# A two-layer hybrid decoder step: the sample's key search by counting, inside the first scan

## The chip, the cores and the metric

The kernel runs on one core of a Trainium2 chip. The metric is the device time of one execution in microseconds (us). Before the change it is 3625.36 us, the median of 3 runs (3624.02 to 3628.87).

The engines of the core work from queues of their own and meet through semaphores: TensorE (PE; PEld is its weight load), VectorE (DVE), ScalarE (ACT), GpSimd (POOL) and SyncE (SP, which here only starts transfers). An engine that waits on a semaphore stops everything queued behind it.

## The reference, cut to what matters

Two layers. Each takes 256 prompt tokens and 8 sample tokens (one for each of 8 sequences that have 2048 past positions in 16 pages of 128). A layer projects the tokens, runs a state-space scan and a sparse attention side by side, merges them and ends with a SwiGLU FFN. The part that the change is about picks, for each sample token, the 256 best of 2049 keys, and attends to these alone:

```
dots  = einsum('bthd,bsd->bths', q_idx, k_idx_all)            # 16 index heads, 2048 past keys + 1 new one
score = einsum('bth,bths->bts', w_idx, relu(dots)) * IDX_SCALE
top_val, top_idx = lax.top_k(score, 256)                      # a set: the softmax below does not ask for its order
k_sel, v_sel = gather_kv(top_idx)                             # through the page table
p = softmax(q . k_sel / sqrt(128));  o = p . v_sel
```

The prompt's attention does the same with 256 keys and its best 64. The scan is `h[t] = a * h[t-1] + b*u[t]` with complex `a`, for 64 groups of 64 states.

## The kernel before, in words

**Tiles.** Tokens lie along the free axis (T = 256 + 8 = 264), features along the 128 partitions. A *block* is 16 matmuls of 128x264 that make 128 output features from 2048 inputs; a *unit* is 8 of them, one 512 KB load into one of 4 ring slots. SP loads unit after unit and is released by `units`, the count of units done. `w_in` has 66 blocks (0 to 65) of 2 units; after it come 8 blocks of one unit for `w_glu`, 32 for `w_br`, then `w_out` and the FFN.

**Order.** Nothing schedules this kernel: each engine's list is written out by hand in the block of that engine, and the layer is a loop of 2 turns (`nc.Fori(0, DEPTH)`). PE's list is what the rest is laid around. It puts blocks of `w_in` between small matmuls of the side work, so that PE has something to do while others prepare the next step. In a layer, after the norm and blocks 0 to 17, PE's list is:

1. index dots and scores of the sample (`sample_dots`, `sample_scores`, chunks of 512 keys; L471, L483), the prompt's index dots (L497), blocks 18 to 25;
2. `s5_in(0)` (inputs of the first 16 state tiles), then blocks 26 to 37 while DVE does `scan(0)`;
3. 12 sums of squares for the norms of queries and keys (L543), with blocks 38 to 41 between them;
4. `s5_out(0)`, `s5_in(1)`, transposes of v, 12 rotations for rotary (L562), transposes of the new k and v;
5. blocks 42 to 53 while DVE does `scan(1)`;
6. the prompt's attention, 16 steps u (8 heads x 2 query blocks): `logits(u)`, `turn_probs(u-1)` (L590), `weigh(u-2)`, and one unit of blocks 54 to 62 behind each;
7. `s5_out(1)`, blocks 63 to 65, the GLU (waits for ACT's gelu, L925), 10 blocks of `w_br`;
8. the transposes of the selected positions (L628), the gathered keys turned and multiplied sequence by sequence (`turn_keys` L640, `sample_logits` L651) with 6 more blocks between, softmax, the weighted values (L686), the rest of `w_br`, `w_out`, FFN.

**The search.** `score` is one row for each sequence (8 partitions x 2056). A *round* of DVE (`best`) is MAX8 (L1157), FIND_INDEX8 (L1159) and MATCH_REPLACE8 (L1161) over that row: it finds 8 keys and strikes them out. 32 rounds find 256. They are spread over DVE's list: 5 before `scan(0)`, 2 in the norms, 4 before the rotations, 8 in the attention, 6 before the GLU, 3 in it, 4 in the first branch blocks. Then the positions are turned into rows of the paged cache (L1257 to L1268), which releases GpSimd's 32 indirect gathers (L1395); those also wait for `glu_done`, since their targets lie in buffers that are used until then.

**The scan.** `scan(half)` has 35 pieces: 15 `fma` steps over 16 chunks at once, 4 doubling steps across the chunks, 16 steps that carry the chunk ends back.

## Time and profile before

| | before |
|---|---|
| time, median of 3 | 3625.36 us |
| the profiled execution's own time | 3623.67 us |
| its span (first to last instruction) | 3621.9 us |
| PE busy | 3411.1 us (94%) |
| DVE busy | 1979.5 us (55%) |
| ACT busy | 924.4 us (26%) |
| POOL busy | 221.6 us (6%) |
| mean PE clock granted | 0.954 of full speed |
| moved by DMA | 530.57 MB, mean 146 GB/s |

The two layers are alike: layer 2 begins at 1816 us of the span and its FFN at 2840 us. In the page, busy time is that of single engines and overlaps; what sets the end is read from PE's waits, and from the granted clock in the stretches around them. Idle time of PE is worth its length; idle time of DVE or ACT is worth something only where PE waits for them.

### The profile page before, as it was taken

What the parts mean: (1) busy time and instruction counts of PE and PEld (TensorE: products, weight loads), DVE (VectorE), ACT (ScalarE), POOL (GpSimd) and SP (SyncE); (2) the same over time, 40 slices, a digit from 0 to 9 for tenths busy, and PEclk for the clock granted to TensorE, in tenths of its full rate; (3) what the DMA queues carried; (4) which work ended last, traced back from release to release, by engine and by line L of the source; (5) the groups of instructions that cost most, each with busy time, mean ns of one, the idle gap of its engine ahead of it and who ended that gap; (6) DMA issues with size and microseconds to landing.
All of it is one profiled execution on the core that took longest, in us unless ns stands there. A gap on an engine that the chain in (4) does not pass through costs nothing.

```text
span 3621.9 us, 55150 instructions
## 1 busy us (share of the span) xinstructions
PE 3411.1 (94%) x21178; PEld 3079.7 (85%) x21178; DVE 1979.5 (55%) x2954; ACT 924.4 (26%) x1354; POOL 221.6 (6%) x235
## 2 busy tenths in 40 slices
PE   7999797889999999999989997979899999999999
PEld 5778676778899999999977785867788999999998
DVE  2168897841245644555421698978311455445553
ACT  1011301100035533343311203021100454333332
POOL 5030000030000000000040200000300000000000
PEclk9989899987999999999999897999889999999999
DMA  5333232352455555555443331423524555555554
GB/s 187 130 111 122 70 123 97 119 182 73 141 172 184 178 187 169 180 180 191 140 168 121 111 133 53 140 92 124 168 87 139 180 183 180 187 167 180 179 193 138
DMA packets 142189, 530.57 MB, mean 146 GB/s; under 512 B 19296, under 2 KB 20576, under 8 KB 141312
## 3 DMA queue, kind: packets, MB, share of 16 engines
q1 hardware_dynamic: 132512, 502.83, 41.5%
q0 software_dynamic: 9216, 25.18, 2.2%
q8 instruction: 68, 1.11, 0.1%
q10 hardware_dynamic: 352, 1.11, 0.1%
q14 instruction: 41, 0.34, 0.0%
HBM read 524.00 MB, written 5.05 MB: 146 GB/s over the span
## 4 chain that ended last, share of the span: by engine, by line
PE 39%; DVE 8%; issue 1%; ACT 1%; POOL 1%; DMA 0%; ACTq 0%; DVEq 0%; SPq 0%
PE main L397 10%; PE main L735 7%; PE main L737 7%; PE main L736 7%; PE main L708 3%; DVE tmp L1102 2%; PE main L421 2%; PE side L686 1%; DVE arena L1110 1%; PE side L497 1%; DVE best_pos L1159 1%; DVE score L1161 1%; DVE top L1157 1%; DVE arena L1135 0%; DVE arena L1111 0%
## 5 line engine op out<-in xcount | busy, mean ns | idle before, releaser
L1308 DVE TENSOR_TENSOR w_ffn_low<-ring,w_ffn_high 128x1024 fp32r<-128x1024 f32 (+1 forms) x480 | 638.6, 1332 | 485.0 <-ACT w_ffn_high L952 484.5
L397 PE MATMUL main<-xn,ring 128*128 128x264 f32 x3648 | 837.5, 393 | 7.6 <-DVE xn L979 7.1
L397 PEld LDWEIGHTS main<-xn,ring 128*128 128x128 f32 x3648 | 706.4, 194 | 136.3 <-issue 11.3
L735 PE MATMUL main<-x_ffn_high,w_ffn_high 128*128 128x264 f32 x2816 | 799.0, 284 | 2.2 <-issue 2.2
L736 PE MATMUL main<-x_ffn_low,w_ffn_high 128*128 128x264 f32 x2816 | 797.7, 283 | 0.0
L737 PE MATMUL main<-x_ffn_high,w_ffn_low 128*128 128x264 f32 x2816 | 797.3, 283 | 0.0
L952 ACT ACTIVATE w_ffn_high<-ring 128x1024 fp32r<-128x1024 f32 (+1 forms) x480 | 549.0, 1144 | 725.5 <-PE main L737 714.4
L735 PEld LDWEIGHTS main<-x_ffn_high,w_ffn_high 128*128 128x128 f32 x2816 | 530.3, 188 | 3.0 <-issue 3.0
L736 PEld LDWEIGHTS main<-x_ffn_low,w_ffn_high 128*128 128x128 f32 x2816 | 530.7, 188 | 0.0
L737 PEld LDWEIGHTS main<-x_ffn_high,w_ffn_low 128*128 128x128 f32 x2816 | 527.8, 187 | 0.0
L735 PE MATMUL main<-hidden_high,w_ffn_high 128*128 128x264 f32 x1408 | 402.5, 286 | 9.1 <-DVE hidden_low L1332 9.1
L737 PE MATMUL main<-hidden_high,w_ffn_low 128*128 128x264 f32 x1408 | 401.3, 285 | 0.0
L736 PE MATMUL main<-hidden_low,w_ffn_high 128*128 128x264 f32 x1408 | 398.6, 283 | 0.0
L397 PE MATMUL main<-proj,ring 128*128 128x264 f32 x1280 | 306.1, 403 | 18.0 <-ACT proj L925 14.4
L397 PEld LDWEIGHTS main<-proj,ring 128*128 128x128 f32 x1280 | 253.8, 200 | 65.4 <-issue 19.8
L735 PEld LDWEIGHTS main<-hidden_high,w_ffn_high 128*128 128x128 f32 x1408 | 266.5, 189 | 10.0 <-issue 10.0
L736 PEld LDWEIGHTS main<-hidden_low,w_ffn_high 128*128 128x128 f32 x1408 | 266.6, 189 | 0.0
L737 PEld LDWEIGHTS main<-hidden_high,w_ffn_low 128*128 128x128 f32 x1408 | 266.2, 189 | 0.0
L708 PE MATMUL main<-xn,ring 128*128 128x264 f32 x1024 | 233.0, 386 | 2.0 <-DVE xn L1249 2.0
L708 PEld LDWEIGHTS main<-xn,ring 128*128 128x128 f32 x1024 | 194.4, 190 | 36.0 <-DVE xn L1249 2.8
L1157 DVE MAX8 top<-score 8x8 f32<-8x2056 f32 x64 | 146.4, 2287 | 7.8 <-ACT score L836 5.8
L1159 DVE FIND_INDEX8 best_pos<-top,score 8x8 uint32<-8x2056 f32 x64 | 146.0, 2281 | 0.0
(261 smaller groups left out, 2661.0 us busy)
## 6 DMA issues: line engine op xcount, KB each, us to landing
ring<-in_w_up SPq DMA_DIRECT2D x352, 512.0 KB, 3.2
ring<-in_w_in SPq DMA_DIRECT2D x264, 512.0 KB, 3.2
ring<-in_w_down SPq DMA_DIRECT2D x128, 704.0 KB, 4.1
ring<-in_w_br SPq DMA_DIRECT2D x64, 512.0 KB, 3.2
ring<-in_w_out SPq DMA_DIRECT2D x64, 512.0 KB, 3.2
ring<-in_w_glu SPq DMA_DIRECT2D x16, 512.0 KB, 3.2
x<-in_x SPq DMA_DIRECT2D x1, 2112.0 KB, 8.5
out_x<-x SPq DMA_DIRECT2D x1, 2112.0 KB, 6.4
```

What stands on the lines that cost most here:

```text
L397: m = mm(main[seq % 4][:, 0:T], ring[:, slot, k * P:(k + 1) * P], moving(kk), start=kk == 0, stop=kk == chunks * kts - 1)
L421: m = mm(main[first % 4][:, 0:T], ring[:, u % 4, k * P:(k + 1) * P], xn[:, 8 * c + k, :], start=c == 0 and k == 0, stop=c == 1 and k == 7)
L497: mm(side[u % 2][:, 0:(b + 1) * P], proj[r:r + ID, QI + h // 2, b * P:(b + 1) * P], proj[r:r + ID, KI, 0:(b + 1) * P], start=True, stop=Tr ...
L708: m = mm(main[seq % 4][:, 0:T], ring[:, slot, k * P:(k + 1) * P], xn[:, 8 * c + k, :], start=c == 0 and k == 0, stop=c == 1 and k == 7)
L735: mm(out, wfh[:, slot, w], high[:, kk, :], start=kk == 0, stop=False)
L736: mm(out, wfh[:, slot, w], low[:, kk, :], start=False, stop=False)
L737: m = mm(out, wfl[:, slot, w], high[:, kk, :], start=False, stop=kk == chunks * kts - 1)
L952: af(wfh[:, s, 0:cols], ring[:, s, 0:cols], ACT.Copy).then_inc(high_ready, 1)
L1102: return m, tt(m, prev, coef.unsqueeze(2).unsqueeze(3).to_broadcast([P, HALF, 2, n]), ALU.mult)
L1157: st.link(v.max(top8[0:NS, :], score[:]))
L1159: st.link(v.max_index(best_pos[:, 8 * i:8 * i + 8], top8[0:NS, :], score[:]))
L1308: tt(wfl[:, s, 0:cols], ring[:, s, 0:cols], wfh[:, s, 0:cols].bitcast(F32), ALU.subtract).then_inc(low_ready, 1)
```

## The change

**The search is replaced.** The scores are now laid out by page: partition 8p + b holds the 128 keys of page p of sequence b, and column 128 the new key (real in the last 8 partitions only). `wide_ws` is a strip of zeros with the weights of the 8 sequences in its middle columns; shifted by 8 for each page it makes `sample_scores` write page p's result into partitions 8p to 8p+7 and add zero elsewhere, all pages into one accumulation of `side[3]`. One copy of 128x129 takes it to `score`.

The 256th best value is then found by 31 halvings over the bits of a float. At each of 32 counts DVE compares 128x129 values with the trial and sums each row (`count_at`), PE sums over the partitions of a sequence with one 128x1 matmul against the constant `same_seq`, and DVE sets the next bit (`bisect`). Each count matmul stands on PE behind one unit of blocks 26 to 41; each `bisect` stands on DVE ahead of one of the first 32 pieces of `scan(0)`.

`pick` runs behind `scan(0)`: ties at the threshold are counted and cut, running counts give each chosen key its rank, PE spreads the ranks of each sequence over 128 partitions (6 matmuls of 390 or 260 columns), and DVE counts those below each rank, which gives the 256 rows to gather in `gix`. Blocks 42 and 43 stand between these steps on PE. The 32 rounds, the transposes L628 and the steps L1257 to L1272 are gone; the new key is always the last of the 256, so `hide` is made from one flag.

**The attention is moved.** Blocks 42 to 53 no longer stand ahead of it. It stands on PE right behind the rotations, with blocks 48 to 62 (30 units, 5 for every 3 steps u) between its steps, and on DVE inside `scan(1)`: `masked(u)` and `normed(u-1)` ahead of each second piece.

```diff
                 def attend_units(u):
+                    return u // 3 * 5 + u % 3 * 2
...
+                    def counting(i, s):
+                        seq = 26 + s
+                        pe.wait_ge(bank_free[seq % 4], seq // 4 + 1 + i)
+                        for c in range(2):
+                            ...
+                            m.then_inc(units, 1)
+                            pe.wait_ge(count_ready, i * 8 + (2 * s + c + 1))
+                            mm(side[0][:, 0:1], same_seq, n_over, start=True, stop=True).then_inc(total_ready, 1)
+                    pe.wait_ge(bu_copied, 32)
+                    with pe.Fori(0, 4) as i:
+                        for s in range(4):
+                            counting(i, s)
+                    pe.wait_ge(ties_counted, 1)
+                    mm(side[0][:, 1:2], same_seq, n_above, start=True, stop=True)
+                    mm(side[0][:, 2:3], before_seq, n_equal, start=True, stop=True).then_inc(ties_placed, 1)
+                    w_in_unit(42, 0)
+                    pe.wait_ge(picked, 1)
+                    mm(side[0][:, 3:4], before_seq, prefix[:, P:NK], start=True, stop=True)
+                    mm(side[0][0:NS, 4:5], is_seq, above[:, P:NK], start=True, stop=True).then_inc(picks_placed, 1)
+                    w_in_unit(42, 1)
+                    pe.wait_ge(per_seq_ready, 1)
...
                     for u in range(2 * NH + 2):
                         if u < 2 * NH:
                             logits(u)
+                        for j in range(attend_units(u), attend_units(u + 1)):
+                            w_in_unit(48 + j // 2, j % 2)
                         if 1 <= u <= 2 * NH:
                             turn_probs(u - 1)
                         if u >= 2:
                             weigh(u - 2)
-                        w_in_unit(54 + u // 2, u % 2)
...
+                    def count_at(values, bound):
+                        tsc(counted, values, bound, 0.0, ALU.is_ge, ALU.add, accum_out=n_over).then_inc(count_ready, 1)
+                    def bisect(n):
+                        if n >= 32:
+                            return
+                        dve.wait_ge(total_ready, n + 1)
+                        ...
+                            bit = 1 << (31 - n)
+                            st.link(tsc(refused, total, target, float(bit), ALU.is_lt, ALU.mult))
+                            st.link(stt(trial, refused, bit >> 1, trial, ALU.bitwise_or, ALU.bitwise_xor))
+                        if n < 31:
+                            count_at(signed, trial.bitcast(F32))
...
-                    best(5, 0)
                     dve.wait_ge(bu_copied, 32)
-                    scan(0)
+                    scan(0, bisect)
                     dve.wait_ge(hs_saved, 1)
                     dve.sem_inc(scan_done, 1)
+                    pick()
...
-                    scan(1)
+                    scan(1, attend)
...
-                    pe.wait_ge(sel_ready, 1)
-                    for h in range(2):
-                        m = nc.tensor.transpose(side[0][:, h * NS:(h + 1) * NS], sel[:, h * P:(h + 1) * P], ident[0:NS, 0:NS])
-                    m.then_inc(selt_ready, 1)
-                    pe.wait_ge(gix_ready, 1)
```

DVE's list at the start of `scan(0)`, before (two rounds' worth of the search, then the scan's first pieces; an `fma` piece is two products into `tmp` and three sums into `arena`):

```order
L1159 MAX_INDEX best_pos<-top,score 8x8
L1161 MATCH_REPLACE score<-top,score 8x2056
L1102 TENSOR_TENSOR tmp<-hs,apow 128x256 x2
L1110 TENSOR_TENSOR arena<-arena,tmp 128x32x8
L1111 TENSOR_TENSOR arena<-arena,tmp 128x16x8
L1112 TENSOR_TENSOR arena<-arena,tmp 128x16x8
L1102 TENSOR_TENSOR tmp<-arena,apow 128x512 x2
L1110 TENSOR_TENSOR arena<-arena,tmp 128x32x16
L1111 TENSOR_TENSOR arena<-arena,tmp 128x16x16
L1112 TENSOR_TENSOR arena<-arena,tmp 128x16x16
```

The same engine and place now (`cut` holds the one-column values of the search; the 129 scores of a partition lie in `proj`):

```order
L1199 TENSOR_TENSOR tmp<-arena,apow 128x512 x2
L1207 TENSOR_TENSOR arena<-arena,tmp 128x32x16
L1208 TENSOR_TENSOR arena<-arena,tmp 128x16x16
L1209 TENSOR_TENSOR arena<-arena,tmp 128x16x16
L1147 TENSOR_SCALAR cut<-side,cut 128x1
L1148 SCALAR_TENSOR_TENSOR cut<-cut 128x1
L1130 TENSOR_SCALAR proj,cut<-proj,cut 128x129
L1199 TENSOR_TENSOR tmp<-arena,apow 128x512 x2
L1207 TENSOR_TENSOR arena<-arena,tmp 128x32x16
L1208 TENSOR_TENSOR arena<-arena,tmp 128x16x16
L1209 TENSOR_TENSOR arena<-arena,tmp 128x16x16
```

Behind each of the first 32 pieces stand three instructions, two of one column and one of 129; the rounds ahead of the scan are gone.

PE's list from the last input matmuls of `scan(0)` to the norms' first sums of squares, before (blocks 26 to 37 in a loop of three turns):

```order
L517 MATMUL side<-proj,bbt 128x264 x32
L401 UNCONDITIONAL_BRANCH
L401 ISA
L392 ISA
L397 MATMUL main<-xn,ring 128x264 x32
L388 REGISTER_ALU
L392 REGISTER_ALU
L397 MATMUL main<-xn,ring 128x264 x32
L401 REGISTER_ALU
L401 COMPARE_AND_BRANCH
L543 MATMUL side<-tmp,consts 128x264 x3
```

And now the end of that stretch: the last count of a turn, the loop's end, the steps of `pick` (matmuls from `cut` and `proj` into `side`) and single units between them:

```order
L563 REGISTER_ALU
L564 MATMUL side<-cut,consts 128x1
L567 REGISTER_ALU
L567 COMPARE_AND_BRANCH
L572 MATMUL side<-cut,consts 128x1
L573 MATMUL side<-cut,consts 128x1
L436 MATMUL main<-xn,ring 128x264 x8
L576 MATMUL side<-proj,consts 128x1
L577 MATMUL side<-proj,consts 8x1
L436 MATMUL main<-xn,ring 128x264 x8
L585 MATMUL side<-proj 128x390 x2
L585 MATMUL side<-proj 128x260
```

A count (L564) stands behind every 8 matmuls, and behind the loop each step of `pick` is waited for ahead of the next unit.

PE's list at the branch blocks, before (L622 are the new key's dots, L628 the transposes of the positions, L640 and L651 the gathered keys of a sequence):

```order
L397 MATMUL main<-proj,ring 128x264 x16
L622 MATMUL side<-proj 8x8x2 x4
L628 MATMUL side<-consts,apow 128x8 x2
L633 ISA
L640 MATMUL side<-consts,bbt 128x128 x8
L397 MATMUL main<-proj,ring 128x264 x8
L640 MATMUL side<-consts,bbt 128x128 x8
L651 MATMUL side<-proj,cc 128x2 x8
```

And now:

```order
L412 MATMUL main<-proj,ring 128x264 x16
L673 MATMUL side<-proj 8x8x2 x4
L678 ISA
L685 MATMUL side<-consts,bbt 128x128 x8
L412 MATMUL main<-proj,ring 128x264 x8
L685 MATMUL side<-consts,bbt 128x128 x8
L696 MATMUL side<-proj,cc 128x2 x8
```

The transposes L628 and the wait ahead of the keys' first transposes are gone; nothing else moved here.

## Rows read from the trace of the kernel before

**Rows 1.** VectorE grouped by line: xcount, busy us, mean ns, idle before.

```profile
L1157 DVE MAX8 top<-score 8x8 f32<-8x2056 f32 x64 | 146.4, 2287 | 7.8 <-ACT score L836 5.8
L1159 DVE FIND_INDEX8 best_pos<-top,score 8x8 uint32<-8x2056 f32 x64 | 146.0, 2281 | 0.0
L1161 DVE MATCH_REPLACE8 score<-top,score 8x2056 f32<-8x2056 f32 x64 | 145.4, 2272 | 0.0
L1211 DVE RECIPROCAL small<-small 128x1 f32<-128x1 f32 x32 | 5.1, 159 | 0.6 <-ACT proj L903 0.6
L1089 DVE TENSOR_SCALAR bias<-bias 128x128 f32<-128x128 f32 (+1 forms) x4 | 1.0, 260 | 0.1
```

**Rows 2.** TensorE's waits, 1816 to 2840: total us, times, longest.

```profile
PE side L590 <- DVE proj L1212: 20.2, 15, 6.4
PE side L562 <- DVE tmp L1043: 12.4, 5, 10.6
PE side L640 <- DMA bbt<-in_ck,gix: 8.9, 2, 7.2
PE main L397 <- ACT proj L925: 7.2, 1, 7.2
PE side L628 <- DVEq L1258: 4.1, 1, 4.1
PE side L483 <- ACT arena L831: 2.0, 2, 1.2
PE main L397 <- DVE proj L1232: 1.2, 1, 1.2
```

**Rows 3.** TensorE's timeline: start, us, instructions [idle before, releaser].

```profile
2176.03 1.66 PE L543 MATMUL side<-tmp,consts 128*128 128x264 f32 x4 [2.23 <-ACT tmp L872]
2267.64 85.61 PE L397 MATMUL main<-xn,ring 128*128 128x264 f32 x384
2364.11 5.47 PE L421 MATMUL main<-xn,ring 128*128 128x264 f32 x16
...
2488.42 31.45 PE L397 MATMUL main<-proj,ring 128*128 128x264 f32 x128 [7.16 <-ACT proj L925]
2575.92 1.85 PE L651 MATMUL side<-proj,cc 128*128 128x2 f32 x16
```

**Rows 4.** timeline of VectorE in the first scan of layer 2.

```profile
2087.54 1.29 DVE L1102 TENSOR_TENSOR tmp<-arena,apow 128x512 f32<-128x512 f32 x2
2090.39 1.29 DVE L1102 TENSOR_TENSOR tmp<-arena,apow 128x512 f32<-128x512 f32 x2
...
2143.19 0.65 DVE L1102 TENSOR_TENSOR tmp<-arena,apow 128x480 f32<-128x480 f32 x1
...
2145.53 0.66 DVE L1102 TENSOR_TENSOR vnat<-arena,apow 128x480 f32<-128x480 f32 x1
...
2175.12 0.31 DVE L1146 COPY hs<-arena 128x288 f32<-128x288 f32 x1
```

**Rows 5.** ScalarE's timeline, second copy of new keys and values.

```profile
2269.74 0.57 ACT L889 ACTIVATE rs<-side 8x512 f32<-8x512 f32 x1
```

**Rows 6.** stretches: busy PE, PEld, DVE, ACT, POOL; PEclk, DMA, GB/s.

```profile
2488.00:2494.00 6.00, 5.58 (x13) 4.36 (x14) 5.90 (x6) 0.10 (x2) 0.00 (x0) 0.51 0.00 0
2628.00:2655.00 27.00, 26.96 (x127) 26.87 (x126) 0.00 (x1) 0.00 (x0) 0.00 (x0) 0.50 0.00 0
```

**Rows 7.** timeline of GpSimd, first and last of 32 gathers.

```profile
2563.85 1.01 POOL L1395 DMA_INDIRECT bbt<-in_ck,gix  x1 [539.42 <-DVE gix L1268]
...
2602.64 0.95 POOL L1395 DMA_INDIRECT proj<-in_ck,gix  x1 [0.30 <-issue]
```

**Rows 8.** DMA view, 2560 to 2604: packets, MB, share; KB, landing us.

```profile
q0 software_dynamic: 2417, 7.95, 57.3%
ring<-in_w_br SPq DMA_DIRECT2D x5, 512.0 KB, 4.9
```

**Rows 9.** the same view of 2521 to 2556 us, no gathers.

```profile
ring<-in_w_br SPq DMA_DIRECT2D x9, 512.0 KB, 3.2
```

More of the change, by code:

```diff
@@ L204, in build @@
         powers = apow[:].rearrange("p a b c -> p (a b c)")
-        sel, hide = powers[0:NS, 0:TOPK_S], powers[0:NS, TOPK_S:2 * TOPK_S + 1]
-        sel_t, sel_row, page_sum = powers[:, 520:536], powers[:, 536:552], powers[:, 552:568]
-        in_page = powers[:, 576:832].rearrange("p (h b n) -> p h b n", h=2, n=NPAGES)
+        hide = powers[0:NS, TOPK_S:2 * TOPK_S + 1]
+        idle = proj[:, QI:QI + 8, :].rearrange("p a t -> p (a t)")
+        NK = P + 1
+        score, signed, counted = (idle[:, j * NK:(j + 1) * NK] for j in range(3))
+        above, equal, prefix = (idle[:, j * NK:(j + 1) * NK] for j in range(3, 6))
+        per_seq = idle[:, 3 * (NK + 1):(3 + NS) * (NK + 1)].rearrange("p (b n) -> p b n", b=NS)
+        by_rank = idle[:, (3 + NS) * (NK + 1):(4 + NS) * (NK + 1)]
+        rank_of = idle[:, (4 + NS) * (NK + 1):(4 + NS) * (NK + 1) + TOPK_S]
+        below = idle[:, 0:3 * (NK + 1)].rearrange("p (b n) -> p b n", n=NK + 1)
+        sign, target, n_over, tau, n_above, n_equal, room, seg_first = (cut[:, j:j + 1] for j in range(8))
+        trial, refused = cut[:, 8:9].bitcast(U32), cut[:, 9:10].bitcast(U32)
+        new_in = cut[0:NS, 10:11]
+        sel_col = cut[:, 12:15]
         new_dots, new_prob, new_prob_t = powers[0:NS, 832:896], powers[0:64, 896:904], powers[0:NS, 904:968]
@@ L273, in build @@
         pool_turn = sem("pool_turn")
-        sel_ready, selt_ready, gix_ready = sem("sel_ready"), sem("selected_turned"), sem("gather_rows_ready")
+        count_ready, total_ready = sem("count_ready"), sem("total_ready")
+        ties_counted, ties_placed, picked, picks_placed = sem("ties_counted"), sem("ties_placed"), sem("picked"), sem("picks_placed")
+        per_seq_ready, spread_ready, spread_used, gix_ready = (
+            sem("per_seq_ready"), sem("spread_ready"), sem("spread_used"), sem("gather_rows_ready"))
         new_dots_ready, new_own, new_prob_ready = (
@@ new lines, in _ @@
+                    mm(side[0][:, 3:4], before_seq, prefix[:, P:NK], start=True, stop=True)
+                    mm(side[0][0:NS, 4:5], is_seq, above[:, P:NK], start=True, stop=True).then_inc(picks_placed, 1)
+                    w_in_unit(42, 1)
+                    pe.wait_ge(per_seq_ready, 1)
+                    for h in range(2):
+                        for g in range(3):
+                            n = min(3, NS - 3 * g)
+                            if h == 1:
+                                pe.wait_ge(spread_used, g + 1)
+                            mm(side[1 + g][:, 0:n * (NK + 1)], rank_of[:, h * P:(h + 1) * P],
+                               per_seq[:, 3 * g:3 * g + n, :].rearrange("p b n -> p (b n)"), start=True, stop=True).then_inc(spread_ready, 1)
+                        w_in_unit(43, h)
@@ L1094, in scan @@
+                    def scan(half, between=None):
                         tiles = slice(HALF * half, HALF * half + HALF)
@@ L1490 @@
     own = np.repeat(np.eye(NS, dtype=f32), NIH, axis=0)
-    page_first = np.tile(PAGE * np.arange(NPAGES, dtype=f32), (P, 1))
+    part, pick = np.arange(P), np.arange(TOPK_S, dtype=f32)
+    same = part[:, None] % NS == part[None] % NS
+    same_seq, before_seq = same.astype(f32), (same & (part[:, None] < part[None])).astype(f32)
+    is_seq = (part[:, None] % NS == np.arange(NS)).astype(f32)
+    has_new = part >= P - NS
+    new_key = np.stack([np.where(has_new, 1.0, 0.0), np.where(has_new, 0.0, NEG)], axis=1).astype(f32)
+    rank = np.stack([part, part + P], axis=1).astype(f32)
     of_seq, of_seq_t = np.zeros((P, NS * NH), f32), np.zeros((P, NS), f32)
```

218 lines of the change are left out of this document (116 added, 102 removed).

## The prediction

> **What bounds the kernel now.** I read the page first: PE is busy 94% of a span of 3621.9 us, VectorE 55%. So VectorE's time counts only where PE waits for it. Grouped by line, the search of VectorE is three passes over a row of 2056 scores, 2.287, 2.281 and 2.272 us each, 64 times in the two layers, 438 us in all [rows 1]. Next I read PE's waits from the start of layer 2 to its FFN [rows 2]; the totals of the whole trace are twice these within a few per cent, so one layer is worked out and doubled. In the attention PE waits 20.2 us in 15 pieces for `normed`, because half a round or more stands on VectorE between two steps, and 6.4 us of it at the start, when blocks 42 to 53 end before `scan(1)`. At the rotations it waits 12.4 us, of which 10.6 for VectorE, which does four rounds there. At the gathered keys it waits 4.1 us for the last rounds, then 7.2 and 1.7 (8.9) for the keys, whose gathers those rounds release. The last reading is the clock: behind a wait of 7.16 us four blocks took 31.45 us [rows 3], where four cost 28.5 at 7.13 (85.61 us for 12 blocks [rows 3]), and the granted clock was 0.51 in the first 6 us of them, the 1.2 GHz level [rows 6]. A unit behind the 6.4 us wait took 5.47 [rows 3] instead of its usual 3.6. So a long wait costs its length and 2 to 3 us more.
>
> The prices that I use: a block 7.13 us, a unit 3.56, a matmul of 264 columns 0.446 [rows 3]; one that is hardly more than a weight load 0.23 (8 in 1.85 us, two instructions each [rows 3]); a piece of the scan 2.85 us in its first part (2087.54 to 2090.39) and 2.34 in its last (2143.19 to 2145.53) [rows 4]; a one-column instruction of VectorE 0.16 and one of 128 columns 0.26 [rows 1].
>
> **The change, part by part, for one layer.**
>
> *Scores.* As many columns pass through PE as before (16 x 128 for 4 x 512). PE's waits for ScalarE, which turned from copying scores to the next relu (L483, 2.0 us [rows 2]), go with the copies: **-2.0** (0 to -3).
>
> *Counting.* The 16 blocks are no new work. New on PE are 32 count matmuls at 0.23: 7.4 us, and 0.5 for the last of ScalarE's copies, which the loop now waits for (a copy takes 0.57 [rows 5]): **+7.9**. Does PE also wait for the counts? The count that PE needs behind unit n+1 is made by VectorE right after total n, ahead of a piece of the scan, so PE has a unit's 3.56 us of slack for it. But VectorE must get through a piece and a bisect in the time of a unit and a count, 3.79 us. A bisect is two one-column instructions, one of 129 and its accumulator read: 0.16 + 0.16 + 0.26 and some 0.2 for the read and the gaps, 0.8. With a piece that is 3.65 in the first part, 3.1 in the last. So PE sets the pace and waits for nothing, with little to spare. No row shows an instruction with such an accumulator between two engines' waits: if it costs 0.6 the answer stands, if it costs 1.2 the first 15 pieces take 4.05 and the stage 4 us more. I take the near end, since the rows of its size say so.
>
> *The end of the first scan.* This is the new wait. VectorE is held to PE's pace, so behind the last total it still has two one-column instructions, four pieces and the copy: the thirteenth piece of the last part would begin at 2143.19 + 10 x 2.34 = 2166.6, and the copy ended at 2175.43 [rows 4], so 8.8 us, then three instructions of `pick` (1.0). PE has nothing ahead of that wait: **+10.2** (8 to 12). Behind it the clock is down, as behind the 7.16 us wait: **+3.0** (2 to 6).
>
> *Pick.* Four weight-load matmuls (0.9) and 2080 columns of spreading, 7.9 matmuls of 264 (3.5): **+4.4**. VectorE's steps lie beside a unit each: behind `picks_placed` some 3 us (one instruction over 1040 elements, at twice a 512-element product's 0.65 [rows 4], and half a dozen short ones), behind each half of the spread 4.5 to 5.5 us beside 1.7 us of spreading and a unit. The running sum is not in the trace: between 0.26 (128 columns [rows 1]) and 0.65 (480 columns [rows 4]); either hides behind unit 42, so 0, at worst +1. For that sum the Trainium skill ("DVE: opcode table, instruction layouts, handler registers and perf-mode slots", on feedback between stages) says that it runs at half throughput; an estimate from that is 0.4 us, and no run here shows it yet.
>
> *Norms.* PE's 2.23 us wait for the first square [rows 3] was for the scan's end; now the squares wait only for block 43's copy, about 1.0: **-1.2**.
>
> *Rotations.* VectorE comes free right behind `skip(0)`, with no rounds to do: **-10.6** [rows 2]. The attention then starts at once, and it needs the copies of new keys and values, whose second ended at 2270.31 [rows 5], where block 42 began at 2267.64 [rows 3]: **+2.7**.
>
> *Attention in the scan.* Its 20.2 us of waits [rows 2] and the slow unit (5.47 for 3.6, -1.7 with rounding) go if VectorE keeps up: a step u costs PE 5/3 x 3.56 and about 1.0 for its small matmuls, 6.9; VectorE two pieces and the step's short instructions, 5.7 + 0.8, later 4.7 + 0.8. PE sets the pace again, and the scan ends about 8 us before PE's last step (four short pieces behind the last `normed`). **-21.9** (-14 to -22).
>
> *GLU, selection, gathers.* Without rounds `glu_done` comes sooner: -0.4 of 1.2 [rows 2]. The wait for the positions, 4.1, the two transposes, 0.3, and the waits for keys, 8.9, go: GpSimd has `gix` long before `glu_done`, gathers every 1.25 us (31 steps in 38.8 us [rows 7]), and PE has 10 blocks, 71 us, ahead of the first key. The slow clock behind the 7.2 us wait goes too, -3.0 by the same price as above. **-16.7** (-12 to -20).
>
> What this moves is a burst: 26 gathers in 32.5 us beside unit loads that come every 3.56 us, instead of every 6.2 as between `turn_keys`. The gathers' queue took 57.3% of 44 us for 7.95 MB, 315 GB/s; 26 of 0.26 MB are 21.6 us of all engines, 66% of the burst. A unit (0.52 MB) every 3.56 us at that rate asks for 47%. The sum is 113%, so the burst stretches by about 4 us or the loads fall behind by as much; they are read three units ahead, 10.7 us, and landed in 4.9 us beside the gathers, 3.2 without [rows 8, 9]. I take 0, at worst +5. The Trainium skill ("DMA: Bandwidth & Descriptors", "Queues, rings and completion order") says that each DMA engine goes round robin between its queues, packet by packet. By that rule the loads get half of each engine, more than their 47%, and the sum stays; the 4.9 us landing agrees, though at a lower demand.
>
> The constants grow by 0.26 MB, at most 1.8 us at the page's mean of 146 GB/s, and GpSimd's start loses a handful of instructions: 0 once.
>
> **The sum.** -2.0 + 7.9 + 10.2 + 3.0 + 4.4 - 1.2 - 10.6 + 2.7 - 21.9 - 16.7 = -24.2 us a layer, -48.4 for two. The profiled execution took 3623.67 us, 1.7 below the median of the runs, which is inside their spread. 3623.67 - 48.4 = 3575.3: I predict **3575 us**. VectorE's busy time should fall by more, some 370 us, and nearly all of that is worth nothing.
>
> **The rivals.**
>
> *VectorE sets the pace of both interleavings.* For it: only 0.14 us of slack in the first 15 pieces, and 0.4 a step in the attention. Against: the rows give 0.8 for a bisect. At 1.2 it is +4 in the counting and about +4 in the attention's first half, 8 us a layer: **3591**. Chance 0.10.
>
> *The clock stays down through `pick`.* The new 10 us wait is followed by units with waits between them. At the 1.2 GHz level the two blocks (14.3) and 4.4 us of matmuls take 18.7 more, against the 3.0 that I count: +15.7 a layer, **3607**. Against: four blocks behind a like wait lost only 3.0 [rows 3], and I find no wait between the units. Chance 0.10. The Trainium skill ("TensorE: Matmul & The Clock Gate", on oscillation) warns of exactly this: work broken by idle gaps can run throttled each time. Behind the 7.16 us wait the trace agrees for the first 6 us, and not beyond.
>
> *The weighted values at full clock.* L686's 27 us ran at a granted clock of 0.50 with PE busy throughout [rows 6]. If the calmer stage before kept the level at 2.4 GHz, half goes, 13.5 a layer: **3548**. Against: the softmax ahead of it leaves PE idle as before. Chance 0.07.
>
> *Slower: the scan is paced by the search.* If a round trip for a count is dear (semaphores both ways, a PSUM read, three dependent instructions), every piece waits for it. The 32 pieces are 15 x 2.85, four doubling ones of about 2.3 and 13 x 2.34, 82 us; with b for each bisect the stage takes 82 + 32b instead of PE's 32 x 3.79 = 121. The gain of 24.2 is eaten at b = 2.0, two and a half times my price; at 2.1 the time is **3632**. Chance 0.04.
>
> *The change does not do what it says*: counts or gathers bring some other wait (a bank, a buffer) that eats the gain. I see none in the lists. Chance 0.03, near 3624.
>
> **How the numbers follow.** My forecast has 0.66, with its own range of 3562 to 3590 from the bounds above. The range of 3556 to 3600 takes in the first rival and what lies between the others and the forecast; it leaves out most of the clock rival (0.07), the values at full clock (0.06), and the last two (0.07). Two measurements of this kernel can be told apart from about 0.2%, 7 us. Faster by more: 0.66 + 0.10 + 0.10 + 0.07 = 0.93. Slower: 0.04. Within: 0.03.
>
> **What would show it.** In the profile of the changed kernel: 32 count matmuls a layer with no wait of PE for `count_ready`; VectorE idle before each bisect; one PE wait of about 10 us for VectorE's `ties_counted`; no wait above 1 us between `pick`'s units; PE's waits at `normed`, at the rotations beyond the first, and at the gathered keys gone; gathers from the end of the GLU on, with unit loads landing within 10 us. I am wrong on the pace if PE waits behind each unit of blocks 26 to 41, wrong on the burst if PE waits for the ring in the first branch blocks, and wrong on the clock if blocks 44 to 47 still run at 0.5.

## The result, and the profile after

| | before | after |
|---|---|---|
| time, median of 8 runs each | 3624.07 us | 3553.24 us |
| ratio, 95% interval | | 0.9807 [0.9796, 0.9818] |
| profiled execution, its span | 3623.67, 3621.9 us | 3553.0, 3551.2 us |
| PE busy | 3411.1 us | 3409.5 us |
| DVE busy | 1979.5 us | 1602.6 us |
| mean PE clock granted | 0.954 | 0.962 |

The change takes 70.8 us away. The forecast was 48.4 and its range ended at 3556, so the sign was right and the time 2.8 us outside the range.

The waits of TensorE in layer 2 of the changed kernel, up to the start of its FFN (engine, line, releaser: total us, times, longest), to be laid beside [rows 2]:

```profile
PE side L572 <- DVEq L1157: 10.4, 1, 10.4
PE side L594 <- ACT tmp L910: 7.7, 8, 1.4
PE main L412 <- ACT proj L963: 7.2, 1, 7.2
...
PE side L613 <- DVE tmp L1081: 3.3, 7, 0.5
PE side L464 <- DVE tmp L1081: 3.0, 7, 0.5
PE side L631 <- ACT rs L927: 2.7, 1, 2.7
```

The waits for `normed` (20.2), for the positions (4.1) and for the gathered keys (8.9) are gone, and so is the long one at the rotations (10.6 of 12.4; the pieces of 0.5 stay as L613, 3.3 in all). The wait for the ties (L572) and the one for the new keys' copy (L631) are new. Over the whole trace the list of waits adds up to 201 us before and 132 after, 34.5 us a layer where 34.0 were forecast; 2 of the 69 us are the first wait of the kernel, which went from 21.9 to 19.8 us.

The timeline of TensorE at the end of the counting and in the pick (start, us, instructions, [idle before, releaser]):

```profile
2163.33 3.81 PE L560 MATMUL main<-xn,ring 128*128 128x264 f32 x16
2166.97 0.28 PE L564 MATMUL side<-cut,consts 128*128 128x1 f32 x2
2177.60 0.59 PE L572 MATMUL side<-cut,consts 128*128 128x1 f32 x2 [10.35 <-DVEq L1157]
...
2178.48 5.25 PE L436 MATMUL main<-xn,ring 128*128 128x264 f32 x16
2183.57 0.28 PE L576 MATMUL side<-proj,consts 128*128 128x1 f32 x2
2183.78 0.20 PE L577 MATMUL side<-proj,consts 128*8 128x1 f32 x2
2183.90 3.83 PE L436 MATMUL main<-xn,ring 128*128 128x264 f32 x16
2187.57 1.91 PE L585 MATMUL side<-proj 128*128 128x390 f32 x6
```

No unit of blocks 26 to 41 waits for its count (3.64 from a unit's start to its count, 0.14 more to the next unit: 3.78 a pair). The wait of 10.35 us is there, one unit behind it takes 5.25 instead of 3.7, and from then on nothing waits in the pick. The next two units take 3.83 and 3.72, so the rival by which the clock stays down through the pick did not come.

VectorE around a bisect (same columns):

```profile
2060.76 0.42 DVE L1209 TENSOR_TENSOR arena<-arena,tmp 128x256 f32<-128x256 f32 x1
2061.43 0.22 DVE L1147 TENSOR_SCALAR cut<-side,cut 128x1 uint32<-128x1 f32 x1 [0.25 <-PE side L564]
2061.68 0.16 DVE L1148 SCALAR_TENSOR_TENSOR cut<-cut 128x1 uint32<-128x1 uint32 x1
2061.87 0.35 DVE L1130 TENSOR_SCALAR_CACHE_REDUCE proj<-proj,cut 128x129 f32<-128x129 f32 x1
...
2177.64 0.43 DVE L1158 TENSOR_TENSOR_SCAN proj<-consts,proj 128x129 f32<-128x129 f32 x1 [0.15 <-DVE proj L1156]
```

VectorE idles 0.25 us ahead of a bisect: PE sets the pace, with that much to spare. The running sum took 0.43 us. The Trainium skill ("DVE: opcode table, instruction layouts, handler registers and perf-mode slots", on feedback between stages) says that it runs at half throughput, 0.4 us by the prediction's estimate; the trace agrees.

Where the time went shows in stretches cut at the same instructions in both traces. Each row is from, to and length of a stretch, then the busy us (instructions) of PE, PEld, DVE, ACT, POOL, then granted clock, DMA share, GB/s. Layer 2 before: first blocks up to the index dots; scores up to block 26; GLU and ten branch blocks; gathered keys up to the weighted values; w_out; FFN:

```profile
1836.39:1979.17 142.78, 139.42 (x614) 116.04 (x615) 34.70 (x114) 11.31 (x33) 29.08 (x23) 0.98 0.42 137
1979.17:2085.15 105.98, 102.18 (x435) 75.46 (x434) 61.93 (x109) 29.29 (x83) 34.36 (x35) 0.85 0.32 105
...
2488.42:2556.88 68.46, 67.24 (x289) 56.42 (x289) 65.47 (x60) 3.13 (x8) 0.00 (x0) 0.96 0.39 131
2556.88:2627.49 70.61, 54.98 (x318) 48.61 (x317) 12.33 (x30) 10.64 (x19) 30.91 (x34) 0.80 0.52 172
...
2655.55:2716.52 60.97, 59.98 (x256) 50.47 (x256) 13.79 (x32) 0.00 (x0) 0.00 (x0) 0.95 0.38 129
2716.52:3622.00 905.48, 890.07 (x6880) 871.10 (x6880) 445.27 (x557) 323.02 (x322) 0.00 (x0) 1.00 0.52 173
```

The same stretches after:

```profile
1799.28:1940.92 141.64, 138.27 (x614) 115.28 (x614) 34.70 (x114) 11.31 (x33) 28.96 (x23) 0.99 0.44 138
1940.92:2043.84 102.92, 101.53 (x460) 78.50 (x459) 27.85 (x88) 27.64 (x80) 33.96 (x35) 0.86 0.35 108
...
2437.55:2504.94 67.39, 66.14 (x289) 55.67 (x289) 7.24 (x19) 3.13 (x8) 24.64 (x26) 0.98 0.66 227
2504.94:2556.52 51.58, 48.95 (x317) 43.94 (x316) 5.54 (x17) 10.53 (x19) 6.27 (x8) 0.90 0.36 111
...
2584.57:2644.26 59.69, 58.71 (x256) 49.61 (x256) 13.79 (x32) 0.00 (x0) 0.00 (x0) 0.97 0.43 132
2644.26:3551.00 906.74, 891.63 (x6880) 872.66 (x6880) 445.42 (x557) 323.12 (x322) 0.00 (x0) 0.99 0.55 172
```

Read PE's busy time, not the length: at the gathered keys nearly the same matmuls (317 instructions for 318) keep PE busy 54.98 us before and 48.95 after, at a granted clock of 0.80 and 0.90. That is 6.0 us a layer beyond the waits, of which the two transposes that are gone account for 0.3; the front, the GLU and w_out give 1.1 to 1.3 each, the FFN takes 1.6 back. These last four have the same waits in both traces, to 0.3 us (length less busy time), and their clock changed all the same.

By stage, layer 2, in us (milestones are the first instructions of each stage; six blocks of `w_in` went from the attention's stretch to the counting's, and are taken out of both at 7.13 us each):

| stage | forecast | measured |
|---|---|---|
| up to block 26 | -2.0 | -4.2 |
| counting, wait for the ties, pick, norms | +24.3 | +21.0 |
| rotations and the attention's start | -7.9 | -7.5 |
| attention | -21.9 | -23.1 |
| GLU to the new key's dots | -0.4 | -1.1 |
| gathers to the weighted values | -16.3 | -19.0 |
| the weighted values and w_out | 0 | -1.3 |
| sum | -24.2 | -35.2 |

The FFN of layer 2 takes 1.3 back, and layer 1 with the kernel's start is 37.1 us shorter. Half of what the span lost is 35.4 us, 11 more than the sum.

### The profile page after: what moved, and what is told of

It reads as the page before. It is cut to its first block and busy times, and to the rows that moved or that the text cites. A ratio compares the mean times of both kernels' runs of the same rounds, so it can differ in the third digit from the quotient of the medians.

```text
span 3551.2 us, 55627 instructions
## 1 busy us (share of the span) xinstructions
PE 3409.5 (96%) x21390; PEld 3095.4 (87%) x21390; DVE 1602.6 (45%) x2970; ACT 919.8 (26%) x1348; POOL 219.7 (6%) x232
## 5 line engine op out<-in xcount | busy, mean ns | idle before, releaser
L412 PE MATMUL main<-xn,ring 128*128 128x264 f32 x2112 | 487.4, 394 | 7.1 <-DVE xn L1017 7.1
L412 PEld LDWEIGHTS main<-xn,ring 128*128 128x128 f32 x2112 | 409.8, 195 | 82.1 <-issue 10.0
L412 PE MATMUL main<-proj,ring 128*128 128x264 f32 x1280 | 295.4, 393 | 17.9 <-ACT proj L963 14.3
L412 PEld LDWEIGHTS main<-proj,ring 128*128 128x128 f32 x1280 | 246.1, 194 | 62.1 <-issue 19.7
L436 PE MATMUL main<-xn,ring 128*128 128x264 f32 x1088 | 256.0, 393 | 0.0
L560 PE MATMUL main<-xn,ring 128*128 128x264 f32 x1024 | 246.6, 396 | 1.5 <-ACT arena L896 1.5
L436 PEld LDWEIGHTS main<-xn,ring 128*128 128x128 f32 x1088 | 209.3, 194 | 35.6
L753 PE MATMUL main<-xn,ring 128*128 128x264 f32 x1024 | 233.0, 386 | 2.0 <-DVE xn L1333 2.0
```

What stands on the lines that cost most here:

```text
L412: m = mm(main[seq % 4][:, 0:T], ring[:, slot, k * P:(k + 1) * P], moving(kk), start=kk == 0, stop=kk == chunks * kts - 1)
L436: m = mm(main[first % 4][:, 0:T], ring[:, u % 4, k * P:(k + 1) * P], xn[:, 8 * c + k, :], start=c == 0 and k == 0, stop=c == 1 and k == 7)
L560: m = mm(main[seq % 4][:, 0:T], ring[:, slot, k * P:(k + 1) * P], xn[:, 8 * c + k, :], start=c == 0 and k == 0, stop=c == 1 and k == 7)
L753: m = mm(main[seq % 4][:, 0:T], ring[:, slot, k * P:(k + 1) * P], xn[:, 8 * c + k, :], start=c == 0 and k == 0, stop=c == 1 and k == 7)
```

## The experiments

Times are medians. "After" is 3553.24 and "before" 3624.07, from the runs above; ratios are to the kernel before, run on the same chip beside each experiment. On these chips the kernel before took 3624.0 to 3625.7, so a difference from "after" is good to some 2 us.

**1. The old kernel without its rounds** (`best(...)` and the other `best_part(...)` gone, only round 0 kept). It measures the search's price in the old place.

> The kernel before, with only the first of its 32 rounds of the search (its eight positions are copied on to fill the 256), so the selection is not the reference's; everything else stands where it stood. It prices the search in the old place. Waits alone: of PE's waits the rotations' 10.6, of the attention's 20.2 all but the 6.4 at its start (blocks 42 to 53 and the second scan start together as before), 1.2 at the first norm or the GLU, and 4.1 before the selection go, 29.7 us a layer; the keys' 8.9 stay, since the gathers still start behind branch(0,0). That is 3564 us. Theory A (every wait removed gives back about a third of its length in granted clock behind it, which is what the pair before/after shows: 34.5 us of waits and 12 of clock a layer): 10 us a layer more, 3544. Rival B (the 12 us are not the clock but PE running freer beside a VectorE with 430 us less work): also some 20 us less than the waits say, but then in the units of stretches at full clock, at a granted clock no higher than before.

Measured: 3589.69 us, 0.9894 [0.9879, 0.9909], a gain of some 36 where 60 to 80 were expected. Its four runs lie between 3582.82 and 3601.25, at mean granted clocks of 0.961 to 0.955. One program gave times 18 us apart, while time multiplied by clock stays within 4 us (3439 to 3443), so nearly all of the difference is the clock; the waits were traced in the slowest run alone. TensorE's waits in layer 2:

```profile
PE side L590 <- DVE proj L1211: 18.9, 15, 6.4
PE side L640 <- DMA bbt<-in_ck,gix: 10.7, 2, 7.2
PE side L562 <- DVE tmp L1043: 3.6, 8, 0.5
```

The first row is the surprise. With no round on VectorE, TensorE still waits 18.9 us for `normed`, where it waited 20.2 [rows 2], 6.4 of it at the start both times. VectorE at such a step:

```profile
2377.34 0.42 DVE L1203 CUSTOM_DVE_ANT_0 proj<-side,bias 128x256 f32<-128x256 f32 x1 [4.75 <-PE side L581]
...
2377.88 0.29 DVE L1211 TENSOR_SCALAR proj<-proj,small 128x128 f32<-128x128 f32 x1
```

It stood idle for 4.75 us until the logits came. The wait is the chain logits(u), `masked(u)`, `normed(u - 1)`, `turn_probs(u - 1)`, and in the old order nothing stands on TensorE between its first and its last link: the unit comes behind `weigh`. My reading of those 20.2 us was wrong.

**2. The new kernel without the counting** (`counting` replaced by `w_in_blocks(26, 16)` and one count; `if n >= 1: return` in `bisect`).

> The changed kernel with one count and one bisect of the 32, so the cut is not found and the selection is wrong; pick, norms, attention and gathers stay. It prices the counting in the new place. Waits and work: 31 counts at 0.22 (6.8 us), the 10.35 us wait for the ties (the scan then ends before block 41 does, since VectorE no longer waits for PE) and the slow unit behind it (1.5): -18.7 a layer, 3553 - 37 = 3516 us. Theory A, with a third of the wait as clock (3.5 for 1.5): 3512. Rival B sees VectorE with 45 us less work a layer and nothing else: 3512 too, but by faster units in blocks 26 to 41.

Measured: 3514.43 us, 0.9691 [0.9676, 0.9706], -39 from after. The wait for the ties is gone from the list and the first unit of the pick takes 3.81 us. So the counting costs 19.4 us a layer: 10.35 of wait, 6.8 for 31 counts at 0.22, and a rest of 2.3, which is slow clock as far as the first unit shows it (3.81 for 5.25).

**3. The gathers late again** (`gix_ready` released behind the dots of the new keys).

```diff
-                        dve.sem_inc(gix_ready, 1)
...
                     tt(new_dots, side[2][0:NS, 0:64], of_seq, ALU.mult).then_inc(new_own, 1)
+                    dve.sem_inc(gix_ready, 1)
```

> The changed kernel, with the positions released to GpSimd only behind the dots of the new keys, where the old kernel released them. It brings back the wait for the gathered keys (7.2 + 0.5 and 1.7 us a layer) and takes the burst of gathers from under the first branch blocks. Waits alone: +9.4 a layer, 3553 + 19 = 3572. Theory A: behind them 2.5 to 3.5 us of slow clock a layer on top, 3577 to 3579, the granted clock behind the wait 0.5 for some us. Rival B (the clock or the units do not follow the waits): 3572.

Measured: 3575.19 us, 0.9862 [0.9847, 0.9878], +22. The waits that came back are 14.0 us in the two layers together, less than I expected, and the time behind them is more. The stretch from the new key's dots to the weighted values, and its waits, in layer 2:

```profile
2518.57:2579.44 60.87, 51.32 (x316) 45.80 (x316) 5.57 (x17) 10.63 (x19) 30.92 (x34) 0.88 0.61 199
...
PE side L685 <- DMA bbt<-in_ck,gix: 6.9, 2, 5.3
```

9.3 us longer than after, 6.9 of it waits and 2.4 a longer busy time for the same matmuls; in layer 1 (740 to 806 us of the two traces) it is 12.9 us longer, 7.1 of it waits and 5.8 busy time. So 14 us of waits cost 22.

**4. The wait for the ties filled with idle matmuls.**

```diff
+                    for _ in range(22):
+                        mm(side[1][:, 0:T], ident, cosq, start=True, stop=True)
                     pe.wait_ge(ties_counted, 1)
```

> The changed kernel with 22 idle matmuls of 264 columns (0.446 us each at full clock, 9.8 us) put into the 10.35 us wait for the ties. Nothing is removed and the wait stays covered, so what changes is the granted clock behind it alone. Theory A: the slow unit behind it (5.25 for 3.7) and the spreading run at full clock, -1.5 to -3 us a layer: 3547 to 3550. Rival B (the clock behind does not come from this wait): 3553; and if the last idle matmul runs over the release, up to 0.4 a layer more.

Measured: 3545.44 us, 0.9779 [0.9765, 0.9792]: -7.8, more than Theory A allowed. Nothing is removed, and the waits that PE had are filled with work almost as long, so this is granted clock alone. The kept trace is of the slowest of its five runs (3549.5, 3.5 below the trace of after); it shows where the clock came back, not the whole of it. Behind the fill:

```profile
2177.60 0.38 PE L574 MATMUL side<-cut,consts 128*128 128x1 f32 x2 [0.46 <-DVEq L1159]
...
2178.07 3.81 PE L436 MATMUL main<-xn,ring 128*128 128x264 f32 x16
```

The unit takes 3.81 for 5.25, and further on, among the norms, the first block takes 7.28 where it took 8.78 in the changed kernel. These two are 2.9 of the 3.5 us that the stretch from the counting to the norms is shorter in layer 2.

**5. The unit moved back behind `weigh` in the new kernel.**

```diff
-                        for j in range(attend_units(u), attend_units(u + 1)):
-                            w_in_unit(48 + j // 2, j % 2)
                         if 1 <= u <= 2 * NH:
                             turn_probs(u - 1)
                         if u >= 2:
                             weigh(u - 2)
+                        for j in range(attend_units(u), attend_units(u + 1)):
+                            w_in_unit(48 + j // 2, j % 2)
```

> The changed kernel, with one line moved back: in a step of the attention the unit matmuls stand behind `weigh(u - 2)` again, as in the old kernel, and not between `logits(u)` and `turn_probs(u - 1)`. The run without rounds showed that the old attention waits for `normed` 0.9 us a step even with no round on VectorE (38.0 us of waits against 40.7). Order theory: the wait is the chain from the logits through `masked` to `normed` of the step before, and it goes only because units stand in it. Here it comes back, 0.95 us or more in some 15 steps, 14 to 17 us a layer: 3553 + 31 = 3584 by waits alone, 3588 to 3594 with a share of slow clock. The prediction's reading (the waits came from rounds on VectorE): there are no rounds, so at most what the scan's pieces delay, 3553 to 3560.

Measured: 3588.76 us, 0.9902 [0.9886, 0.9919], +35.5. The wait for `normed` is back, in every step:

```profile
PE side L640 <- DVE proj L1296: 16.7, 15, 1.8
```

The order theory holds. Its waits are 33.7 us in the two layers together, and hardly any clock is lost on top: PE is busy 3412.1 us where it was 3409.5.

**6. The same line alone, in the old kernel.**

```diff
                             logits(u)
+                        w_in_unit(54 + u // 2, u % 2)
...
                             weigh(u - 2)
-                        w_in_unit(54 + u // 2, u % 2)
```

> The kernel before, with only that line moved the other way: the unit of an attention step stands between `logits(u)` and `turn_probs(u - 1)`; rounds and scan stay where they are. Order theory: of the 20.2 us of waits for `normed` a layer the 6.4 at the start stay; of the other 13.8 the unit hides what VectorE can keep up with (a step of VectorE with its 1.5 passes takes 4.6 us, one of PE 4.6), so about 10 go: 3624 - 20 = 3604 by waits, 3597 with a third of them as clock. The prediction's reading (rounds between the steps): the rounds are still there, 3618 to 3625.

Measured: 3577.45 us, 0.9872 [0.9855, 0.9888]. One line moved gives 47 us, two thirds of what the whole change gives, with all the rounds in place. Waits in layer 2:

```profile
PE side L562 <- DVE tmp L1043: 11.8, 6, 9.4
PE side L640 <- DMA bbt<-in_ck,gix: 9.2, 2, 7.0
PE side L628 <- DVEq L1258: 4.1, 1, 4.1
PE side L590 <- DVE proj L1212: 2.8, 1, 2.8
```

20.2 us for `normed` became 2.8; even of the 6.4 at the start the unit hides a part. The other waits stand where they stood. I had expected 10 of the 20.2 to go, because VectorE's 4.6 us a step might not keep up; it does.

**7. Real work in the wait for the ties.** Three units stand ahead of it and everything behind moves up: the pick and the norms take units 43.1 to block 49, the attention 26 units.

```diff
+                    w_in_unit(42, 0)
+                    w_in_unit(42, 1)
+                    w_in_unit(43, 0)
                     pe.wait_ge(ties_counted, 1)
...
-                    return u // 3 * 5 + u % 3 * 2
+                    return u // 3 * 5 + u % 3 * 2 if u <= 9 else 15 + (u - 9) * 11 // 9
...
-                            w_in_unit(48 + j // 2, j % 2)
+                            w_in_unit(50 + j // 2, j % 2)
```

> The changed kernel with real work in the wait for the ties: three units (42, 42, 43) stand ahead of it, the pick and the norms take the units that follow (up to block 49), and the attention in the second scan has 26 units instead of 30, 15 in its first nine steps and 11 in its last nine; the table of far powers gets a place of its own. By waits: -10.35 and up to +3 in the attention, where VectorE's 5.7 + 0.8 a step meets PE's 6.2, so -8.5 a layer, 3536 us. Theory A, clock behind the wait too (1.5 to 3 a layer): 3530. By what the filled wait gave in the last runs (7.8 us for the clock alone): 3528.

Measured: 3529.22 us, 0.9740 [0.9724, 0.9757]: 24 us less than the changed kernel, 95 less than the old one, with nothing of the work left out.

```profile
2153.78 10.93 PE L436 MATMUL main<-xn,ring 128*128 128x264 f32 x48
2164.54 0.28 PE L575 MATMUL side<-cut,consts 128*128 128x1 f32 x2
```

The three units end as the ties arrive, no wait between. The attention with 26 units waits for VectorE 0.4 us in all, where I allowed 3.

**8. Idle matmuls around the weighted values** (4 and 1 in the softmax's waits, one ahead of each sequence). This is the rival of the prediction that had 0.07. The changed kernel itself took 27.46 us of TensorE for these matmuls at a granted clock of 0.50, the old one 27.47, so the rival did not come; the run asks whether it could.

> The changed kernel with idle matmuls of 264 columns around the weighted values of the sample: four in the softmax's 1.9 us wait, one in the 0.4 us wait, and one ahead of each of the eight sequences (8 x 0.446 = 3.6 us of added work a layer). The stretch took 27.5 us at a granted clock of 0.50 in both kernels. If the clock is all that holds it, and the idle matmuls keep the upper level, it takes 13.7 + 3.6: -10 a layer, 3533. If its matmuls of two columns bring the clock down whatever stands between them: the added work at the lower level, +7 a layer, 3567. If the clock rises and the small matmuls are no faster for it: +3.6 a layer, 3560.

Measured: 3567.81 us, 0.9850 [0.9833, 0.9866], +14.6, the second of the three answers. The first two groups of small matmuls, 16 instructions (8 matmuls) each, and the idle matmul between, two instructions:

```profile
2564.77 2.02 PE L737 MATMUL side<-tmp,arena 128*128 128x2 f32 x16
2566.65 1.23 PE L733 MATMUL main<-consts 128*128 128x264 f32 x2
2567.67 3.41 PE L737 MATMUL side<-tmp,arena 128*128 128x2 f32 x16
```

The first group ran at the upper level, 0.13 us an instruction, the next and all later ones at the lower, 0.21, and an idle matmul there cost 1.0 us instead of 0.45. So these matmuls are faster at the upper level, and the clock fell behind the first group although an idle matmul stands ahead of each.

**9. The search moved, the attention not.** The changed kernel with `scan(1)` without `attend`, covered by `w_in_blocks(48, 12)`; the attention behind it has six units.

```diff
+                    w_in_blocks(48, 12)
...
-                            w_in_unit(48 + j // 2, j % 2)
+                            w_in_unit(60 + j // 2, j % 2)
...
-                    scan(1, attend)
+                    scan(1)
...
+                    for n in range(0, 4 * NH + 1, 2):
+                        attend(n)
```

> The changed kernel with the attention behind the second scan, as in the old kernel: 12 blocks (48 to 59) cover the scan, and the attention has the six units of blocks 60 to 62 left, one in every third step, between `logits` and `turn_probs`; the search stays in the first scan, the table of far powers gets a place of its own. It prices the move of the attention. If VectorE's scan needs no more than the 85.6 us of 12 blocks, no wait stands there; but the 12 steps without a unit show the bare chain from the logits to `normed`, 1.0 to 1.3 us each: 12 to 16 us of waits a layer, 3577 to 3585 by waits, 3585 to 3595 with a third of them as clock. The rival (the chain is short enough, the move itself was worth nothing): 3553 to 3560.

Measured: 3594.67 us, 0.9918 [0.9902, 0.9933], +41. Its wait for `normed` in layer 2:

```profile
PE side L642 <- DVE proj L1299: 18.6, 10, 10.6
```

10.6 us stand at the start, where the 12 blocks end before the scan, and the rest in the steps without a unit. Against run 6, where the unit's place is mended and nothing else changed, the search moved without the attention is 17 us slower (3594.67 against 3577.45); with the attention in the scan it is 24 us faster.

**10. The old kernel with the line moved and without rounds.**

> The kernel before with both edits: only the first round of the search (the selection is not the reference's) and the unit of an attention step between `logits` and `turn_probs`. It closes the sum: what the rounds cost the old kernel once the order is mended. Waits: rotations 16, selection 8.2, the last 5.9 at `normed` and 2 elsewhere go from e_unit_between, 32 in all: 3577 - 32 = 3545 by waits, 3535 with a third as clock. If the parts add, this plus the price of counting (39, e_no_count) less that of the early gathers (22, e_late_gather) is the changed kernel, so 3536; 10 us or more from it would say that the moved attention has a gain or a loss of its own.

Measured: 3555.21 us, 0.9808 [0.9793, 0.9823], where 3536 was expected. Against run 6 the waits fall by 25 us over the trace (the rotations' from 23.7 to 7.2, the selection's 8.2 gone), and the time by 22; no clock came with them. So once the order is mended the rounds cost 22 us, and counting, at 39 in its own place, is the dearer search, until its wait is filled: run 7 takes 24 off. What pays for it are the earlier gathers (22, run 3) and the attention in the scan. The sum did not close by 19 us: this kernel plus counting less early gathers is 3572, and the changed kernel has 3553. Run 9 points at what is missing in it: counting binds 16 blocks and the pick two to the first scan, which leaves 15 for the second scan and the attention where the old kernel had 21. One after the other they do not get by with 15 (37.7 us of waits for `normed` over the trace); with the attention inside the scan they do, with none.

**11 and 12. Three and six idle matmuls between blocks 0 and 1**, where nothing waits.

> The changed kernel with three idle matmuls of 264 columns (0.446 us each) between blocks 0 and 1, where PE waits for nothing. Only the time at which everything behind them stands moves, by 1.34 us a layer. If the granted clock follows the waits alone, the time rises by the work, 2.7 us: 3556. Rival B (part of the 12 us a layer that the sum missed is where the slow stretches happen to fall): it departs from that by several us either way.

> As e_shift3, with six: +5.4 us, 3558.5, if the clock follows the waits alone; several us away from it if it hangs on where things fall.

Measured: 3557.40 and 3561.53 us, 0.9816 [0.9803, 0.9830] and 0.9827 [0.9814, 0.9841]: +4.2 and +8.3 for 2.7 and 5.4 us of work. Waits and the idle matmuls' own speed did not change, so where things fall counts for 1.5 and 3 us here. Shifts this small do not explain the 22 that the sum missed; a large shift, like that of the attention, was not tried alone.

## Why the prediction was wrong

*What held.* PE sets the pace of the counting (3.78 a pair for 3.79), a bisect takes 0.72 us to the scan's next piece (0.8 forecast), the wait for the ties is 10.35 us (10.2), the pick's units wait for nothing, the rotations' long wait and the keys' go, the early burst of gathers costs nothing. In that burst, 2469 to 2510 us of the trace after, the queues and the landing of a unit load were:

```profile
q0 software_dynamic: 2159, 7.10, 49.6%
q1 hardware_dynamic: 1581, 5.76, 41.0%
...
ring<-in_w_br SPq DMA_DIRECT2D x10, 512.0 KB, 6.3
```

6.3 us is inside the 10.7 that the loads have; TensorE never waits for the ring. The sum of the waits was right: 34.0 us a layer forecast, 34.5 measured.

*The step that failed: the price of the clock behind a wait.* The forecast nets it to -1.7 us a layer (+3.0 behind the ties, -3.0 at the keys, -1.7 for the slow unit). Measured is 11 us a layer more than the whole sum, with the waits as forecast and the added matmuls within 1 us of it. The rest is the time PE takes for the same matmuls. The work that the forecast adds is 11.5 us a layer (7.4 of counts, 4.4 of pick, less 0.3), yet PE's busy time fell by 0.8 a layer (3411.1 to 3409.5): that is 12.3 us a layer won back where 1.7 were forecast. In layer 2 the stretches say where. The gathered keys gave 6.0 instead of 3.0, the attention 3.3 instead of 1.7 (its six blocks taken out), the scores 0.6 with 25 instructions more, and the front, the rotations, the GLU and w_out 1.0 to 1.3 each. I had read the price behind one wait of 7.16 us [rows 3, 6] and applied it once to each group of waits; the keys had three waits close together (4.1, 7.2, 1.7), and a clock of 0.80 over their 70.6 us says that the lower level held for some 28 of them, against 10 of 51.6 after. About a third of the error is the +3.0 behind the ties: the wait does cost that (2.3 by run 2, 3.9 a layer by run 4), but the stretch from the first count to the rotations had slow units before as well, behind its 2.23 us wait [rows 3]: its busy time grew by 11.4 us beyond the six blocks, with 11.8 of new matmuls in it, so the net is near 0.

A rival would be that TensorE simply runs freer beside a VectorE with 377 us less to do. A unit at the upper level takes the same in both traces, so it does not. First before, with a pass of the search beside it, then after:

```profile
2404.83 3.73 PE L421 MATMUL main<-xn,ring 128*128 128x264 f32 x16
2299.64 3.73 PE L436 MATMUL main<-xn,ring 128*128 128x264 f32 x16
```

Runs 3 and 4 show that this is the clock and that waits bring it down: 20 us of waits filled with idle work gave 8 us back, 14 us of waits put back cost 22. But there is no fixed price. For each microsecond of wait (all of each trace's waits added up), 0.4 us of clock came with run 4, 0.6 with run 3, 0.5 with run 6 (47 us for 31 of waits), 0.3 with runs 2, 7 and 9, 0.1 with run 5 (35.5 for 33), none with run 10. Nor is all of it the price of a wait nearby: the front, the GLU and w_out won 1.1 to 1.3 us each with their own waits unchanged, about what the small shifts of runs 11 and 12 moved. How much hangs on where the slow stretches fall stays open; run 1 has one program 18 us apart by the clock.

*The right number for the wrong reason.* The -20.2 at `normed` was right, its cause was not. I wrote that half a round or more stands on VectorE between two steps. The old kernel's own trace refutes it. VectorE at two steps in turn, and TensorE's wait in each:

```profile
2403.51 0.29 DVE L1204 CUSTOM_DVE_ANT_0 proj<-side,bias 128x128 f32<-128x128 f32 x1 [2.56 <-PE side L581]
2404.33 0.44 PE L590 MATMUL side<-consts,proj 128*128 128x128 f32 x2 [0.95 <-DVE proj L1212]
2409.12 0.42 DVE L1204 CUSTOM_DVE_ANT_0 proj<-side,bias 128x256 f32<-128x256 f32 x1 [0.19 <-DVE score L1161]
2410.00 0.33 PE L590 MATMUL side<-consts,proj 128*128 128x128 f32 x1 [1.02 <-DVE proj L1212]
```

Behind one pass of the search VectorE had been idle 2.56 us when the logits came, behind two it had just come free; TensorE waited 0.95 and 1.02. A wait that hardly changes with the load is hardly a wait for the load. The chain is as long without it (run 1), and one line of TensorE's order hides it (runs 5 and 6). The moved unit stood in the diff, and the prediction did not price it by itself.

*The attribution.* The gain of 70.8 is 47 for the unit's place (35 if it is the last edit made, run 5), and 24 for all the rest: -22 for the rounds' waits, +39 for counting, -22 for the early gathers, and a remainder of some -19. I put the remainder down to the attention inside the scan, which makes good the blocks that the counting took, but it is a difference of several medians, not a run, and holds whatever the parts do to each other. Taken back from the changed kernel by itself, that move is worth 41 (run 9), so the prices depend on the order in which the edits are made.

## What to carry to other kernels

When an engine waits for a short chain over other engines, look first at what stands between the chain's first and last link in its own order, and whether the other engine was idle ahead of it: moving one piece of independent work into the chain may give more than taking the other engine's load away. A wait that is filled is worth more than its length wherever the clock falls behind it (24 us for 20.7 of waits in run 7), so real work moved into the one long wait that a change creates (run 7) is the first thing to try. And count the filler: a new interleaving that binds blocks to one place takes them from another.

## What the runs showed of the hardware

The granted clock cost or gave back between nothing and 0.6 of a wait's length, and differed between executions of one program (0.955 to 0.961 in run 1, 18 us). In run 8 the clock fell behind the first of eight groups of eight matmuls with two columns, with an idle matmul of 264 columns ahead of each group; an instruction of such a group takes 0.13 us at the upper level and 0.21 at the lower one. A `tensor_scalar` of 129 elements with a sum beside it takes 0.35 us, and the running sum of 129 takes 0.43.
